# Attention stage of a hybrid decoder layer: head work ahead of the projection chunk in each place of TensorE's program

**Profile.** How to read it: one execution, slowest core, us unless ns; L and a number is a source line. 1 busy time by engine, 2 the same in 40 slices (tenths; PEclk the granted TensorE clock), 3 DMA queues, 4 the chain that set the end, 5 groups by cost and what they waited for, 6 DMA issues and landing times.

```text
span 2048.4 us, 35464 instructions
## 1 busy us (share of the span) xinstructions
PE 2000.9 (98%) x14076; PEld 1955.8 (95%) x14076; DVE 1190.1 (58%) x1807; ACT 894.0 (44%) x1617; POOL 789.5 (39%) x623
## 2 busy tenths in 40 slices
PE   8999999999999999999999999999999899999998
PEld 6999999999999999999999999999999899999998
DVE  7444665665664524777511536676767667777654
ACT  6444444544442234666511235343435544444431
POOL 0111111111111122222221144455555999999830
PEclk9999999999999999999999999999999999999999
DMA  8125444344254321111111243334344655444132
GB/s 298 43 82 182 138 150 159 100 160 161 88 206 153 101 73 37 48 48 45 42 42 52 74 133 108 116 138 152 139 151 174 216 169 169 145 147 140 62 128 85
DMA packets 99817, 248.52 MB, mean 121 GB/s; under 512 B 22827, under 2 KB 35479, under 8 KB 97571
## 3 DMA queue, kind: packets, MB, share of 16 engines
q1 hardware_dynamic: 99652, 246.25, 35.9%
HBM read 193.70 MB, written 54.87 MB: 121 GB/s over the span
## 4 chain that ended last, share of the span: by engine, by line
PE 80%; POOL 8%; DVE 5%; ACT 2%; DMA 2%; issue 2%; SPq 0%; POOLq 0%; ACTq 0%; DVEq 0%
PE ps L1844 26%; PE ps L1245 24%; PE ps L1898 21%; POOL dn_lo L2292 4%; PE ps L1283 2%; PE ps L1324 2%; DMA dn_raw<-w_ds 1%; POOL dn_sum L2303 1%; PE ps L1315 1%; PE ps L1299 1%; POOL w_lo L2274 1%; POOL dn_raw L2310 1%; POOL dn_raw L2304 1%; POOL dn_sum L2301 1%; PE ps L1256 1%
## 5 line engine op out<-in xcount | busy, mean ns | idle before, releaser
L1245 PE MATMUL ps<-act_lo,w_hi 128*128 128x352 f32 x1056 | 351.5, 333 | 2.5 <-ACT pe_stage L313 2.4
L1245 PE MATMUL ps<-act_hi,w_lo 128*128 128x352 f32 x1056 | 340.3, 322 | 0.0
L1245 PE MATMUL ps<-act_hi,w_hi 128*128 128x352 f32 x1056 | 339.7, 322 | 0.0
L805 POOL TENSOR_TENSOR w_lo<-w_raw,w_hi 128x1024 fp32r<-128x1024 f32 (+1 forms) x44 | 104.7, 2380 | 566.2 <-ACT w_hi L831 566.2
L2274 POOL TENSOR_TENSOR w_lo<-w_raw,w_hi 128x1024 fp32r<-128x1024 f32 (+1 forms) x54 | 133.3, 2469 | 380.0 <-ACT w_hi L1960 380.0
L1245 PEld LDWEIGHTS ps<-act_lo,w_hi 128*128 128x128 f32 x1056 | 199.0, 188 | 4.4 <-ACT pe_stage L313 2.7
L1245 PEld LDWEIGHTS ps<-act_hi,w_hi 128*128 128x128 f32 x1056 | 199.8, 189 | 0.1
L1245 PEld LDWEIGHTS ps<-act_hi,w_lo 128*128 128x128 f32 x1056 | 198.7, 188 | 0.0
L1898 PE MATMUL ps<-op_lo,dn_hi 128*128 128x264 f32 x896 | 184.7, 287 | 10.3 <-POOL dn_lo L2292 5.7
L1898 PE MATMUL ps<-op_lo,up_hi 128*128 128x264 f32 x896 | 184.3, 287 | 7.7 <-issue 3.9
L2445 DVE TENSOR_TENSOR x_res<-x_res,ps 128x528 f32<-128x528 f32 x208 | 141.6, 699 | 77.4 <-PE ps L1898 76.4
(11 more groups left out here) (318 smaller groups left out, 4353.1 us busy)
## 6 DMA issues: line engine op xcount, KB each, us to landing
hid_raw<-hid_dram SPq DMA_DIRECT2D x56, 528.0 KB, 3.9
w_raw<-w_qkv SPq DMA_DIRECT2D x36, 512.0 KB, 5.1
hid_dram<-hid_stage SPq DMA_DIRECT2D x16, 1056.0 KB, 5.0
probs_bc<-probs_dram SPq DMA_DIRECT2D x8, 2048.0 KB, 9.8
up_raw<-w_us SPq DMA_DIRECT2D x32, 512.0 KB, 6.5
dn_raw<-w_ds SPq DMA_DIRECT2D x64, 256.0 KB, 3.6
hid_dram<-hid_stage SPq DMA_DIRECT2D x16, 792.0 KB, 3.5
kcache<-kc SPq DMA_DIRECT2D x16, 512.0 KB, 5.9
```

Of the source, the lines that this page charges most:

```text
L805: pool.tensor_tensor(w_lo[:, b % 2, 0:nk], w_raw[:, b % 2, 0:nk], w_hi[:, b % 2, 0:nk].bitcast(F32), ALU.subtract).then_inc(S["wlo"], 1)
L1245: ins = pe.matmul(pj[c][:, 0:CH], w[:, b % 2, k], x[:, k, c * CH:(c + 1) * CH], start=k == 0 and x is act_lo, stop=k == KD - 1 and w is w_lo)
```

**Timings so far.**

| what | us |
|---|---|
| median of 3 executions | 2053.8 |
| the profiled execution, and its span | 2050.31, 2048.4 |
| TensorE busy over the span | 2000.9 (98%) |
| VectorE, ScalarE, GpSimd busy | 1190.1, 894.0, 789.5 |
| TensorE's waits from 60 to 690 us that the view of waits lists | 2.3 and 0.9 |
| logits of one pair (L1283), start to next start | 0.76 |
| cached logits (L1299), one block | 1.06 |
| maxima of one pair on VectorE (309.73 to 310.57) | 0.84 |
| exponentials of one pair on ScalarE (310.61 to 311.59) | 0.98 |
| reciprocal and scaling on VectorE (313.25 to 314.00) | 0.75 |
| weighing, 1024 and 32 columns (L1140, L1141) | 2.18 + 0.19 |
| combining, 1024 columns (L1151), two of them | 2.04, 3.59 |

**Task.**

```python
# one layer; 1024 prompt tokens and 8 x 4 sample tokens share the weights
h = _rms_norm(x, g_mix)
q, k, v, xb, yb, ga, gb = jnp.split(h @ w_in, SPLITS, axis=-1)
q = _rms_norm(q.reshape(bsz, t, N_HEADS_A, HEAD_DIM), g_q)   # 12 heads of 128, in 3 groups
k = _rms_norm(k.reshape(bsz, t, N_HEADS_A, HEAD_DIM), g_k)
att, kv_rows = attend(q, k, v)             # banded, dilated 1, 4, 16; the groups are combined by their lse
a_out = att.reshape(bsz, t, MERGE_WIDTH) @ w_oa
hr, conv_new, h_last = _conv_rglru(xb, ...)
x = x + (sigmoid(ga) * a_out + sigmoid(gb) * ((hr * gelu(yb)) @ w_ob)) @ w_o
x = x + square(relu(_rms_norm(x, g_mlp) @ w_up)) @ w_down
x = x + sigmoid(_rms_norm(x, g_ple) @ w_ple_gate) * (pe @ w_ple_in)
```

**Change tried.** In TensorE's body of a place the call that projects the next head's chunk moves from the top to the bottom, behind the current head's block. The programs of the other engines and all semaphores stay as they are.

```diff
         def body(cur, nxt, i):
             core = cur is not None and cur < NSTEP
-            project(nxt, i, lagged(cur, nxt, i, 2))
             if core and i < 3:
                 transpose_values(cur, i)
             if cur is not None:
...
                     sample_values(cur, 0)
                 if 1 <= cur <= NSTEP and i < 3:
                     sample_values(cur - 1, i + 1)
+            project(nxt, i, lagged(cur, nxt, i, 2))
```

**Estimate beforehand.** TensorE was taken to bound the attention stage. Added waits of 72 (probabilities) + 27 (weighing) + 27 (cached values' products) - 12 (cached logits) + 12 (place 0) = 126 us, on about 2053, gave 2180 us, range 2125 to 2220.

**Effect.** New time over old: 1.0818, so slower.

The kernel with the new order takes 2220.8 us in the median of four executions (2218.1 to 2223.9), the kernel before 2053.2 beside it: a ratio of 1.0818, with a 95% interval from 1.0799 to 1.0836, or 167.6 us more. The profiled execution took 2223.94 us, the longest of the four, and its span is 2222.1. The forecast was +126 us, and the time lies 0.8 us above its range.

The account below looks back on a forecast made before the run.

Parts of the forecast that it names:

- TensorE bounds the stage and had nothing to gain: Attention stage: TensorE busy 49.69 of 50 us at clock 1.00, almost no idle time to fill; faster given 0.02.
- the waits would come from normalisation ahead of maxima: VectorE normalises chunk i-2 before the logits' maxima; scaled probabilities ready at about 6.3 us, wanted at 5.1; all waits 126 us.
- The step that failed: Whole sum: no matmul added or removed, clock 1.00 in the attention stage, so 126 us of TensorE's waits alone.
- each of the five places in a step at which probabilities are transposed waits about 1.2 us: Transposes of scaled probabilities: TensorE waits about 1.2 us at five places of twelve steps, 72 us.
- longer where VectorE weighs and combines: Between maxima and scaling, VectorE's weighing and combining takes 2.2 to 3.8 us, at four places of three steps: 27 us.
- the cached logits give time back: Attention blocks: cached logits, up to 1.06 us, give back about 12 us of the waits.
- The wait of the first transposes of the values for the copy of the last value chunk: Place 0: transposes directly follow the last value chunk, wait for its copy (0.79 us) and hand-overs; 12 x 1.0 = 12 us.

Follow-up runs that it names:

- all three edits: New order with square sums at the head of the place, place 0's block behind half the chunk, and GpSimd's split behind the scaling in places 3 and 6: 2051.4 us.

**Why the prediction was right about the direction and the cause of the waits, and too low in its sum.**

The main cause of the measured +167.6 us (2053.2 to 2220.8): the square sums of a projection chunk are issued inside the chunk, the chunk now follows the current head's logits, and VectorE's program still normalises that chunk before it takes the maxima of these logits. So the way from the logits to the scaled probabilities goes through sums that do not yet exist, and TensorE waits. With the new order kept and only the two matmuls of the sums moved ahead of the block of head work, the kernel took 2086.8 us: 134 of the 167.6 us went. With TensorE's program left as the change made it, and maxima, exponentials and scaling moved ahead of the normalisation on the other engines, it took 2104.3 us. With the sums moved later, behind 18 and not six of the chunk's 24 matmuls, it took 2414.5 us.

- That TensorE bounds the stage and had nothing to gain: right. Its waits in the stage were 3.2 us before. With the new order and nearly every wait taken away again (3.5 us left), by the sums ahead of the block, half a chunk ahead of the block in the first of the nine places of a step (each holds one chunk and one block), and a later weight split on GpSimd, the kernel took 2051.4 us, ratio 0.9995 [0.9986, 1.0004]. With its hand-overs mended in this way, the order of block and chunk is worth nothing that could be measured.
- That the waits would come from normalisation ahead of maxima: right. Forecast 126 us of added waits, measured 118.4 (121.6 less 3.2). That the two sums lie so close is in part luck: with GpSimd's split, which the forecast did not have, held back, only 84.5 us of added waits were left.
- **The step that failed** is the one that priced a wait at its idle time alone and left TensorE's own work and its clock of 1.00 as they were ("no matmul is added or removed", so the sum held waits alone, and gave the clock nothing, without a reason). The same 14076 matmuls took 54.0 us more of busy time. Behind the waits the granted clock was at its lower level (0.50, 1.2 GHz): 91.2 us of busy time were spent there, which costs up to 45.6 us, against none before. When most of the waiting time was filled with matmuls whose results nobody reads, the loss sank to 0.9 us and the kernel became 28.6 us faster, though it did more work. A term of some 29 to 45 us was missing; with it the sum would have been 155 to 171 us.
- That each of the five places in a step at which probabilities are transposed waits about 1.2 us, and longer where VectorE weighs and combines: right only in the mean. The transposes in the first of these places (place 3, where the cached logits give time back, as the forecast said) waited 0.26 to 0.70 us, those in the next, place 4, 2.7 to 5.0. In place 4 something acts that the prediction did not have: GpSimd splits a weight tile just then (2.36 us), and VectorE's operation on two columns takes up to 2.32 us and not 0.17 until the split is done. With the split held back until the scaling was done, place 4 waited 0.70 to 1.05 us, and 3.1 where VectorE weighs; all waits fell by 33.9 us and the kernel took 2171.7 us.
- The 21.3 us that TensorE waited for ScalarE's copy of the cached logits were not foreseen, but they are no term of their own: with that copy taken first, the same time was spent waiting for the scaled probabilities, 109.7 us against 89.0 + 21.3, and the kernel took 2216.4 us.
- The wait of the first transposes of the values for the copy of the last value chunk, forecast at 12 us: 8.8 us. It went when, with the sums already ahead of the block, half a chunk was put ahead of the block in place 0, the first, and 13.0 us of time went with it.

Not settled: 9.7 us of the added span (173.7 - 164.0) are neither in the list of waits nor in the clock's estimate, and some 14 if the clock cost 41 us. They are nearly all busy time of TensorE, since from 60 to 860 us its busy time (678.2) and the listed waits (121.6) fill the 800 us. That matmuls which used to overlap no longer do over a wait is a guess that no run here singles out: a chunk's matmul lasts 0.32 us and the next one starts after 0.16, so 77 waits could expose 12 us at most, by this estimate.

**What to carry to other kernels.**

When one engine's program is reordered, follow what stands next to each other in the programs of the others: a value that one engine produces inside the moved work can land behind work that another engine takes up only after it, and then moving the producer alone (here two matmuls) can bring most of the time back (134 of 167.6 us) with the reordering in place. Price a new wait on TensorE with the clock behind it: here 118 us of added waits drew some 29 to 45 us more with them. And once a chain of small operations has become the bound, look at what else runs in those microseconds; work on GpSimd that made VectorE's operations longer before as well, but left TensorE no wait, cost 49 us here.

**What the runs showed of the hardware.**

TensorE's clock: after an idle time of 4.95 us the granted clock was 0.50 (1.2 GHz) from 360 to 364 us and 1.00 again from 366 us, with the engine busy from 360.28 on. The Trainium skill, page "TensorE: Matmul & The Clock Gate", section "HAM oscillation — how this bites in real kernels", tells of a kernel whose waits for DMA between bursts of matmuls bring the throttle back each time. This trace agrees, for waits on other engines, with 91.2 us of busy time at the lower level in one stage, but not for each wait: after the same idle time of 2.34 us the clock stayed at 1.00 in the kernel before and was 0.50 in the kernel with all three edits.

VectorE beside GpSimd: while GpSimd's subtraction of 1024 columns ran from 353.93 to 356.29, VectorE's operation on 128x2 elements took 2.00 us (median 0.17), and in another run a scaling of 128x128 took 2.63 us for two instead of 0.55. In the kernel after, 12 of the 48 operations on 128x2 started while such a subtraction ran, took 1.85 to 2.32 us and ended within 0.03 us of its end; the other 36 took 0.17. With the subtraction held back the longest of the 60 small operations was 0.172 us. Not every operation of VectorE is held up: beside the subtraction eight copies of 128x256 out of PSUM took 0.40 us, elsewhere 0.40 to 0.42. The Trainium skill, page "GPSIMD Engine Reference", section "1. Specifications", says that the two engines share their SBUF interfaces; the trace agrees, and shows that an operation of two columns can be held up as long as a large one.
